# A gate block's merge moved ahead of VectorE's modulation slots, and expert weights read in 16 KB runs

**Profile.** How to read it: one execution, slowest core, us unless ns; L and a number is a source line. 1 busy time by engine, 2 the same in 40 slices (tenths; PEclk the granted TensorE clock), 3 DMA queues, 4 the chain that set the end, 5 groups by cost and what they waited for, 6 DMA issues and landing times.

```text
span 2511.1 us, 18766 instructions
## 1 busy us (share of the span) xinstructions
PE 2159.6 (86%) x8278; PEld 1050.6 (42%) x8278; DVE 795.4 (32%) x1095; ACT 123.2 (5%) x256; POOL 55.4 (2%) x99
## 2 busy tenths in 40 slices
PE   5799899997569999999999979888888888888885
PEld 1274455554335555555554443333333333332221
DVE  2110347883534435432002341112111211111116
ACT  0002300000000000000000010000000000000000
POOL 1100000000000000000000000000000000000000
PEclk8899999998779999999999979999999999999997
DMA  9942036763002544554359949999999999999993
GB/s 399 363 137 67 4 125 239 262 237 143 17 0 68 201 170 165 201 201 154 108 203 393 333 146 385 413 413 413 413 413 413 413 414 413 413 414 413 414 413 131
DMA packets 213616, 667.79 MB, mean 266 GB/s; under 512 B 9503, under 2 KB 89459, under 8 KB 182432
## 3 DMA queue, kind: packets, MB, share of 16 engines
q1 hardware_dynamic: 207888, 644.37, 66.6%
q0 software_dynamic: 5232, 19.09, 2.0%
q10 hardware_dynamic: 416, 3.15, 0.3%
HBM read 663.20 MB, written 3.38 MB: 265 GB/s over the span
## 4 chain that ended last, share of the span: by engine, by line
PE 63%; DMA 19%; DVE 13%; SPq 4%; issue 1%; ACT 0%; DVEq 0%; ACTq 0%
DMA ring<-in_w_up_dram 14%; PE ps L686 10%; PE ps L991 10%; PE ps L874 9%; PE ps L715 7%; PE ps L699 7%; PE ps L841 5%; DVE arena L1599 5%; DMA ring<-in_w_ada_dram 4%; SPq L340 3%; PE ps L928 2%; DVE arena L1196 2%; PE ps L642 1%; PE ps L967 1%; PE ps L937 1%; PE ps L785 1%
## 5 line engine op out<-in xcount | busy, mean ns | idle before, releaser
L841 PE MATMUL ps<-ring,arena 128*64 128x512 f32 (+1 forms) x2048 | 462.8, 598 | 112.7 <-DMA ring<-in_w_up_dram 86.5
L686 PE MATMUL ps<-arena,ring 128*128 128x384 f32 x1024 | 344.0, 499 | 30.6 <-ACT arena L1119 24.5
L1196 DVE SCALAR_TENSOR_TENSOR arena<-ring,arena 128x2048 f32<-128x2048 f32 x120 | 282.2, 2352 | 176.0 <-DMA ring<-in_w_ada_dram 171.1
L841 PEld LDWEIGHTS ps<-ring,arena 128*64 128x64 f32 (+1 forms) x2048 | 139.4, 137 | 431.1 <-issue 241.2
L686 PEld LDWEIGHTS ps<-arena,ring 128*128 128x128 f32 x1024 | 199.5, 196 | 174.5 <-issue 38.8
L991 PE MATMUL ps<-arena,ring 128*128 128x384 f32 x768 | 248.4, 486 | 0.0
L874 PE MATMUL ps<-ring,arena 128*64 128x512 f32 x1024 | 223.3, 594 | 0.2
L991 PEld LDWEIGHTS ps<-arena,ring 128*128 128x128 f32 x768 | 145.8, 190 | 102.7 <-issue 1.7
L1633 DVE TENSOR_TENSOR arena<-ps,arena 128x512 f32<-128x512 f32 x16 | 11.1, 692 | 536.7 <-PE ps L841 536.7
L715 PE MATMUL ps<-ring,arena 128*128 128x512 f32 x384 | 166.5, 593 | 3.1 <-DVE arena L1436 3.1
L699 PE MATMUL ps<-arena,ring 128*128 128x384 f32 x512 | 166.4, 486 | 0.0
(11 more groups left out here) (274 smaller groups left out, 1266.3 us busy)
## 6 DMA issues: line engine op xcount, KB each, us to landing
ring<-in_w_gate_dram SPq DMA_DIRECT2D x64, 2048.0 KB, 20.2
ring<-in_w_up_dram SPq DMA_DIRECT2D x64, 2048.0 KB, 23.1
ring<-in_w_down_dram SPq DMA_DIRECT2D x64, 2048.0 KB, 24.6
ring<-in_w_ada_dram SPq DMA_DIRECT2D x48, 2048.0 KB, 14.0
ring<-in_w_in_dram SPq DMA_DIRECT2D x31, 2048.0 KB, 10.9
ring<-in_w_out_dram SPq DMA_DIRECT2D x24, 2048.0 KB, 14.5
ring<-in_w_o_mla_dram SPq DMA_DIRECT2D x8, 1024.0 KB, 5.6
ring<-in_w_o_hy_dram SPq DMA_DIRECT2D x8, 1024.0 KB, 8.1
```

The lines of the kernel that those rows point to most:

```text
L686: mm = pe.matmul(ps[j][:, 0:NT], w[:, k, j * P:(j + 1) * P], hT[:, k, :], start=(k == 0), stop=(k == KD - 1))
L841: mm = pe.matmul(ps[j // 4][64 * half:64 * half + m, :], xe_w[g % 2][:, c0:c0 + m], w[:, k4, half * 512:(half + 1) * 512], start=(k == 0), ...
L1196: ins = dve.scalar_tensor_tensor(sums[:, c, :], w[:, j, :], col, sums[:, c, :], ALU.mult, ALU.add)
```

**Timings so far.**

| | us |
|---|---|
| runs, median of 3 | 2514.11 |
| lowest and highest run | 2510.67, 2514.98 |
| the profiled execution | 2512.93 |
| its span, first to last instruction | 2511.1 |
| PE busy | 2159.6 (86 %) |
| DVE busy | 795.4 (32 %) |
| idle PE time ahead of L841 (gate and up matmuls of the experts) | 112.7 |
| idle PE time ahead of L686 (gates) | 30.6 |

**Task.**

```python
mod = silu(cond) @ w_ada + b_ada            # six rows of 2048 for each of the two groups
...
merged = sigmoid(g_a) * (attn @ w_o_mla) + sigmoid(g_b) * (hy @ w_o_hy)
x = layer_norm(ALPHA * x + gate1 * (merged @ w_out))
...
aff = softmax(tok @ w_router)               # 16 experts
gate, idx = lax.top_k(aff.T, cap)           # each expert picks 16 context, 32 latent tokens
xe = tok[idx]
hid = silu(xe @ w_gate[e]) * (xe @ w_up[e]) # (48, 2048) @ (2048, 1024)
ye = (hid @ w_down[e]) * gate               # (48, 1024) @ (1024, 2048)
```

**Patch.** Three edits. VectorE's loop over the gate blocks issues `merge(b - 1)` ahead of all `ada_slot`s of block `b`. The expert matrices are viewed so that a partition's part of a slot is one contiguous run of 16 KB: for `w_gate` and `w_up` partition `p` holds rows `16 p` to `16 p + 15`, four of them in each slot; for `w_down` each slot is 256 adjacent rows, two a partition. To match, `gather_pair` takes as stationary operand every 16th column of `h2`, and the four transposes take every second column of `hid`.

```diff
-        w_gate_v = t["w_gate"].rearrange("o e (k p) n -> p (o e) k n", p=P)
-        w_up_v = t["w_up"].rearrange("o e (k p) n -> p (o e) k n", p=P)
-        w_down_v = t["w_down"].rearrange("o e (k p) n -> p (o e) k n", p=P)
+        w_gate_v = t["w_gate"].rearrange("o e (p k) n -> p (o e) k n", p=P)
+        w_up_v = t["w_up"].rearrange("o e (p k) n -> p (o e) k n", p=P)
+        w_down_v = t["w_down"].rearrange("o e (j p k) n -> p (o e) j k n", p=P, k=2)
...
-                        k0 = 2 * (j - 8)
-                        sp.dma_start(slot(n, 2, D), w_down_v[:, e, k0:k0 + 2, :]).then_inc(full[n % RING], 16)
+                        sp.dma_start(slot(n, 2, D), w_down_v[:, e, j - 8]).then_inc(full[n % RING], 16)
...
-                    blk = slice((2 * i + kk) * P, (2 * i + kk + 1) * P)
+                    blk = slice(2 * i + kk, D, KD)
...
-                        mm = pe.transpose(ps[2][:, b * P:(b + 1) * P], hid[:, b * P:(b + 1) * P], ident)
+                        c0 = b // 2 * 256 + b % 2
+                        mm = pe.transpose(ps[2][:, b * P:(b + 1) * P], hid[:, c0:c0 + 255:2], ident)
...
-                if GATE_ADA[b]:
-                    ada_slot(n + 1)
                 if b:
                     merge(b - 1)
-                for i in range(1, GATE_ADA[b]):
+                for i in range(GATE_ADA[b]):
                     ada_slot(n + 1 + i)
```

**Outcome.** Run time went down by 2.3%.

| | us |
|---|---|
| before, median of 4 runs | 2514.55 (2510.67 to 2519.37) |
| after, median of 4 runs | 2456.84 (2453.48 to 2458.16) |
| ratio, 95 % interval | 0.9768 (0.9748 to 0.9787) |
| after, the profiled execution | 2457.26 |
| its span | 2455.5 |

A forecast was written before the change was run, and what follows sets the result against it. The gates were held bound by TensorE or its feed (late merges), the experts by DMA at 413 GB/s. 2512.9 less 33.5 and 28.6, plus 0, is 2450.8; with 1.2 for the median, 2452 us, range 2438 to 2485.

The forecast's parts named there:

- Merge: Gates: merging ahead of the ada_slots removes four PE stalls, 24.5 us, and slow-clock runs after them, 9.0 us; gain 33.5 us.
- queued behind it: Gates, DVE: the block's first ada_slot, whose data land at 832.7, ten microseconds after the merge ends, starts as before.
- Rival (d): Gates: the merge's gain is given back by a load or sum made late; 2485 us, 6 in 100.
- Runs: Experts' weight loads: 16 KB runs raise the DMA rate to 425.6 GB/s, 945 us become 916.5; gain 28.6 us.
- The straight line in the length of a run: Weight loads: time per run grows evenly with bytes plus some 8 ns fixed; 16 KB take 615.9 ns, 425.6 GB/s.
- Rival (b): Experts: long runs don't help, being cut up again or the limit lying elsewhere; 2481 us, 16 in 100.
- rival (c): Experts' gate and up loads: runs 64 KB apart collide in HBM; 2516 us at 387 GB/s, 9 in 100.
- The steps in the reads: Gather's stationary columns 64 bytes apart: cost taken as 0, upper end 13.7 us if a load's time doubles.
- The row behind it: Load at L485, two columns 64 bytes apart: median 85 ns against 84 for two adjacent columns at L496.
- Rival (a): First gather: it pays for its step, all 48 calls on the path doubled, 13.7 us; 2466 us, 26 in 100.
- the sum: Whole kernel: profiled 2512.9 us less 33.5 and 28.6, plus 0 for the steps, is 2450.8 us.
- The later groups' gather: Experts, 12 calls each: doubling would add 2.7 us to PE, covered by the 5 us idle left per expert.

The follow-up runs named there:

- e1: Kernel before with only the merge moved ahead of the block's ada_slots; median 2478.05 us, ratio 0.9852 to the kernel before.
- e2: Changed kernel with the merge back in its old place, 16 KB runs and stepped reads kept; median 2490.77 us, ratio 0.9898 to the kernel before.
- e3: Changed kernel with the gather taking adjacent columns again, so columns don't match weight rows; median 2449.29 us, ratio 0.9736 to the kernel before.
- e7: Changed kernel with each gate and up slot one dense 2 MB block, runs 16 KB apart, gather step 4; 2457.39 us, ratio 0.9764 to kernel before.

**Why the prediction held, and the step that failed.**

*Merge, forecast -33.5, measured -34.1.* Each of its steps shows: the four waits are gone, the two halves of a block take 41.44 us without a break, the granted clock is 1.00 from 820 to 1258, and `merge(0)` sits in idle time of DVE. What was named as queued behind it, the first `ada_slot`, starts at 834.18 when its data come. Rival (d) is out: e1 has the whole gain alone.

*Runs, forecast -28.6, measured -30.1 to -30.6 (after against before, e2 and e3 against their partners).* The straight line in the length of a run gave 425.6 GB/s; 428 was measured. Rival (b) is out by the 428. At 428 the forecast's own sum would have gained 945 - 911 = 34 us, and only 30 arrive. A small piece is seen: in the 20 us behind the first gather e1 reads 342 GB/s and e3 335, so the longer runs bring nothing there. The rest stays open. The last `w_down` products take 15.06 us in this execution, at a granted clock of 0.92, where they took 13.95, but that isn't it: in e3 they take 13.95 and the stage is as long.

*Row order, rival (c).* Out: the rate rose, and e7, with another pitch, has nearly the same one (427). The Trainium skill (DMA: Bandwidth & Descriptors, section Latency and other measured facts) tells of losses at row pitches of 512 KiB and more; 64 KiB shows none here, as its trend would have it, and the larger ones no run here shows.

*The steps in the reads, forecast 0, measured +7.3: this step failed.* The words were "So a column in another place costs at most about 1 ns, and 127 of them at most what a load of 128 takes again. I take none". The row behind it had two columns. A load of two columns takes 84 ns where one of 128 takes 192, so nearly all of it is fixed, and the second column may well hide there (that is an argument; no run took it apart). The row said nothing of a stream of 128; it was the nearest row, and too small a sample, as the prediction itself said one paragraph later. Rival (a) is what happened. Its price, 13.7 us, was too high by 6.4 because it doubled all 48 calls: the 15 at half clock (15 x 0.43 = 6.5) pay nothing, since a plain load there takes longer than a stepped one. With the loss in, the sum is 2450.8 + 7.3 - 0.6 - 1.5 + 1.2 for the stage ahead of the gates = 2457.2, the profiled execution. That the forecast of 2452 came within 5 us in spite of the failed step is in part luck: the two gains made up 2.1 of the 7.3 us.

The Trainium skill (SBUF — State Buffer, section on Door 1, the DMA port swizzle) had the rule that told the two kinds of step apart: full rate wants at least two reads in each 16-byte line, so for floats a step of 2 is free and one of 16 isn't. The trace agrees for the gather, 196 ns at a step of 2 and 311 at 16, against 192. In the same place the Trainium skill also gives four floats as how far one can step for free; there the measurement decides, 330 ns at a step of 4. The rule of two reads a line agrees less well for the four transposes of `hid`, which read with a step of 2: their loads take 205 ns in the changed kernel and 140 in the kernel before (medians). That should be hidden wherever PE waits for weights anyway, which is argued and not measured by a run of its own. In the last expert the four transposes take 0.74 us for 0.66.

The later groups' gather, four blocks an expert at 1.31 us for 0.67 and so 2.6 us more, was to be hidden by PE's idle time, and was: e3 and the changed kernel differ by 0.2 us in the rest of the experts. The cover is smaller than it was, 56.6 us for all experts after 112.7.

**What to carry to other kernels.**

An engine that works in order should do first what others wait for, above all where the other job's data come later anyway; the price of the wrong order was the wait and the slower clock behind it, 24.5 and 9 us here. When a layout is turned to lengthen a transfer's runs, the step moves into some engine's reads: count the columns that are read with it on the path, and price them by a row with as many columns, not by one with two. Then put the step where the fewest such reads are on the path: here VectorE's four instructions, not PE's 33 calls.

**What the runs showed of the hardware.**

- A weight load of 128 float columns with a step of 4, 8 or 16 takes 330, 335 and 311 ns at full clock, against 192 adjacent and 196 at a step of 2; at half clock 313 (step 16) against 333 adjacent. Why 16 is cheaper than 8 stays open.
- VectorE, 1024 floats a partition from two inputs: 1.28 us adjacent, 1.95 with both inputs at a step of 16, 1.94 with one.
- Weight streams by the length of a run: 387 GB/s at 2 KB, 409 at 4, 420 to 422 at 8, 427 to 428 at 16. The straight line in bytes held to 0.6 %.
